# Eight block products against seven for the gates of a mixer block, with the operands kept as sums of blocks

## The chip, the cores and the metric

One core of a Trainium2 chip runs the whole program. The metric is the device time of one execution in microseconds: 1794.1 us is the median of three runs of the kernel before (1793.95, 1794.10 and 1797.32).

## The reference

The input x has 1024 tokens of width 1024. The first block normalizes it and projects it by one weight matrix `w_in`; the last 2048 columns of the product are the logits of two gates.

```
u = rms_norm(h, g_mix)
z = u @ w_in                      # 1024 x 1024 by 1024 x 4360
q_a, k_a, v_a, q_b, k_b, v_b, f_b, gate_logits = split(z)
y_a = sliding_window_attention(q_a, k_a, v_a, sinks) @ w_br_swa
y_b = forgetting_attention(q_b, k_b, v_b, f_b + b_forget) @ w_br_fox
gates = sigmoid(gate_logits).reshape(B, S, 2, 1024)
h = h + (gates[:, :, 0] * y_a + gates[:, :, 1] * y_b) @ w_mix_out
```

An MLP of width 4096, a gated projection and a second block (a pooling mixer) follow. All of it is computed to float32 accuracy: every operand of a matmul is kept as two parts, high and low, and a product is three matmuls (high x high, high x low, low x high).

## The kernel before, in words

The order of the work is written out by hand for each engine: `tensor` (TensorE, L613), `scalar` (ScalarE, L984), `vector` (VectorE, L1374), `gpsimd` (L1941) and `sync` (SyncE, L2049), which issues every DMA. Each is a queue in order; they meet in semaphores.

**Operands.** The normalized input stands in columns as UH and UL (high, low; 1024 tokens, eight slices of 128 of the width). The weights come as loads of 256 rows by 512 columns (0.5 MB) in a ring of six slots (`ring`, L147; `fetch`, L2052; `fetch_after`, L2060). ScalarE copies a load to its high part, VectorE subtracts it for the low part, in place of the raw one (`split_to`, L991 and L1381). Both have to be done before TensorE's products of that load (`products`, L638).

**First stage.** TensorE makes the queries of the window attention (qa), keys and values of it (misc), then the queries (qb) and the keys (kb) of the forgetting attention, in `projected` (L720, L1065, L1484). Each of the two goes in two halves of four PSUM banks with 96 matmuls of 512 columns. A finished tile is copied by ScalarE and reduced by VectorE into one of four buffers STG (`spill`, L1009, L1409, L2070) and stored to DRAM. Between qb and kb stands a short sum over the forget gates: VectorE copies its result (L1493), TensorE turns it (L739), ScalarE negates it, and the products of kb take a bank after that.

**Gates.** Four slabs `S_gt` (L193) of 512 columns, each in four column groups j and two token halves h, with eight slices k: 4 x 4 x 2 x 8 x 3 = 768 matmuls (L780). Between the slices, at 128 steps (8 for each s, j), the 16 windows of the sliding window attention are carried out by a list of due times, `window_events` (L281), cut into steps at L308: a window starts every 6.75 steps; its scores, its bias and maximum, its exponentials, its norm (GpSimd), its turns and its products with the values follow at fixed distances. All engines run through the same list. ScalarE copies each gate tile into one of two buffers GST, which is stored (L2145) to the scratch `gates_d`. The splits of the next slab stand at j == 3 in the same loops (L1107, L1540).

**Afterwards.** The values of the forgetting attention are projected (S_vb, tokens 0 to 3, then 4 to 7 with the first events of the heads in between); eight heads follow by a list of due times (`head_events`, L372, cut at L401; step 8 of the list holds 672 of them). Last, per column group j, the two branches are multiplied with their weights, the gates are fetched (`fetch_gates`, L2215), ScalarE applies the sigmoid (L1180), and VectorE multiplies. The MLP already works with seven block products instead of eight, in its own stage.

## Time and profile before

| | |
|---|---|
| median of three runs | 1794.1 us |
| the profiled execution, its time | 1796.0 us |
| its span in the trace | 1794.2 us |
| TensorE busy | 1756.0 us (98%), 8533 matmuls |
| VectorE, ScalarE, GpSimd busy | 1026.9, 671.0, 265.8 us |
| DMA | 215.65 MB, mean 120 GB/s |
| the gates' stage | about 183.4 to 407.5 us of the span |

Matmuls are pipelined and the end of each is modelled, so that a busy share of 98% says that TensorE seldom stood still, and the distance between the starts of neighbouring matmuls, not their duration, says what one costs. A row of the waits gives the time that an engine stood idle before an instruction and what released it: in total, how many times, the longest. In the rows of windows the columns are the stretch and its length, then busy time and number of instructions of PE, PEld, DVE, ACT and POOL, then the clock granted to TensorE, the busy share of the DMA engines and the GB/s that they moved.

### The profile page before, as it was taken

What the parts mean: (1) busy time and instruction counts of PE and PEld (TensorE: products, weight loads), DVE (VectorE), ACT (ScalarE), POOL (GpSimd) and SP (SyncE); (2) the same over time, 40 slices, a digit from 0 to 9 for tenths busy, and PEclk for the clock granted to TensorE, in tenths of its full rate; (3) what the DMA queues carried; (4) which work ended last, traced back from release to release, by engine and by line L of the source; (5) the groups of instructions that cost most, each with busy time, mean ns of one, the idle gap of its engine ahead of it and who ended that gap; (6) DMA issues with size and microseconds to landing.
All of it is one profiled execution on the core that took longest, in us unless ns stands there. A gap on an engine that the chain in (4) does not pass through costs nothing.

```text
span 1794.2 us, 21080 instructions
## 1 busy us (share of the span) xinstructions
PE 1756.0 (98%) x8533; PEld 1478.0 (82%) x8533; DVE 1026.9 (57%) x1377; ACT 671.0 (37%) x1049; POOL 265.8 (15%) x350
## 2 busy tenths in 40 slices
PE   7999999999999999999999999999999999999998
PEld 7888888888899888887888888888887788888886
DVE  5432244432897444489847966984887256445423
ACT  5322244442798331453223323323344244222212
POOL 2000021210786224100000000000002132000101
PEclk9999999999999999999999999999999999999999
DMA  5433524214661454184272256227211112211222
GB/s 178 136 115 133 176 83 129 83 59 113 170 143 35 153 201 151 47 293 165 71 275 101 94 183 239 89 77 288 86 47 36 56 62 100 65 53 42 74 114 94
DMA packets 107600, 215.65 MB, mean 120 GB/s; under 512 B 7984, under 2 KB 28016, under 8 KB 105072
## 3 DMA queue, kind: packets, MB, share of 16 engines
q1 hardware_dynamic: 107504, 214.31, 35.9%
q8 instruction: 67, 1.10, 0.3%
q14 instruction: 29, 0.24, 0.0%
HBM read 170.21 MB, written 44.07 MB: 119 GB/s over the span
## 4 chain that ended last, share of the span: by engine, by line
PE 85%; DVE 6%; DMA 2%; ACT 2%; POOL 2%; issue 1%; SPq 1%; POOLq 0%; ACTq 0%; DVEq 0%
PE PS L649 16%; PE PS L651 16%; PE PS L650 16%; PE PS L883 10%; PE PS L885 10%; PE PS L884 10%; PE PS L625 3%; DVE WB L1705 1%; PE PS L798 1%; DVE PFL L1379 1%; PE PS L753 1%; POOL TF L1990 1%; DMA kb_scratch<-STG 1%; SPq L2084 1%; DMA KO<-kb_scratch 1%
## 5 line engine op out<-in xcount | busy, mean ns | idle before, releaser
L649 PE MATMUL PS<-UH,RHL 128*128 128x512 f32 (+1 forms) x768 | 293.7, 382 | 4.5 <-DVE UL L1379 2.6
L651 PE MATMUL PS<-UH,RHL 128*128 128x512 f32 (+1 forms) x768 | 290.0, 378 | 0.0
L650 PE MATMUL PS<-UL,RHL 128*128 128x512 f32 (+1 forms) x768 | 289.8, 377 | 0.0
L989 ACT ACTIVATE WH<-WB 128x2048 fp32r<-128x2048 f32 x56 | 107.3, 1916 | 295.2 <-PE PS L885 239.7
L1379 DVE TENSOR_TENSOR WB<-WB,WH 128x2048 fp32r<-128x2048 f32 x56 | 128.2, 2289 | 99.7 <-ACT WH L989 99.7
L883 PE MATMUL PS<-WH,AH 128*128 128x512 f32 x448 | 175.1, 391 | 4.0 <-DVE H L1666 2.3
L883 PE MATMUL PS<-AH,WH 128*128 128x512 f32 x448 | 174.6, 390 | 0.0
L884 PE MATMUL PS<-WB,AH 128*128 128x512 f32 x448 | 174.4, 389 | 0.0
L885 PE MATMUL PS<-WH,AL 128*128 128x512 f32 x448 | 174.4, 389 | 0.0
L885 PE MATMUL PS<-AH,WB 128*128 128x512 f32 x448 | 174.3, 389 | 0.0
L884 PE MATMUL PS<-AL,WH 128*128 128x512 f32 x448 | 174.3, 389 | 0.0
L649 PEld LDWEIGHTS PS<-UH,RHL 128*128 128x128 f32 x768 | 145.4, 189 | 30.7 <-issue 4.7
L1379 DVE TENSOR_TENSOR RHL<-RAW,RHL 128x1024 fp32r<-128x1024 f32 (+3 forms) x89 | 114.5, 1303 | 95.9 <-ACT RHL L989 95.6
L651 PEld LDWEIGHTS PS<-UH,RHL 128*128 128x128 f32 x768 | 145.3, 189 | 26.9
L650 PEld LDWEIGHTS PS<-UL,RHL 128*128 128x128 f32 x768 | 145.4, 189 | 24.7
L1946 POOL TENSOR_SCALAR SM<-SM 128x1 f32<-128x1 f32 x48 | 22.7, 473 | 808.4 <-ACT SQ L1000 652.2
L989 ACT ACTIVATE RHL<-RAW 128x1024 fp32r<-128x1024 f32 (+3 forms) x89 | 89.3, 1026 | 135.6 <-DMA RAW<-in_w_in 34.4
L649 PE MATMUL PS<-RHL,UH 128*128 128x512 f32 x320 | 125.8, 393 | 0.9 <-ACT GST L989 0.9
L651 PE MATMUL PS<-RHL,UL 128*128 128x512 f32 x320 | 124.7, 390 | 0.0
L650 PE MATMUL PS<-RHL,UH 128*128 128x512 f32 x320 | 124.6, 389 | 0.0
L883 PEld LDWEIGHTS PS<-WH,AH 128*128 128x128 f32 x448 | 84.1, 188 | 22.9 <-DVE H L1666 3.6
L885 PEld LDWEIGHTS PS<-WH,AL 128*128 128x128 f32 x448 | 84.1, 188 | 17.7
(219 smaller groups left out, 3247.8 us busy)
## 6 DMA issues: line engine op xcount, KB each, us to landing
WB<-in_w_ff SPq DMA_DIRECT2D x32, 1024.0 KB, 9.4
AH<-uf_scratch SPq DMA_DIRECT2D x21, 1024.0 KB, 5.3
AL<-uf_scratch SPq DMA_DIRECT2D x21, 1024.0 KB, 7.4
RAW<-in_w_in SPq DMA_DIRECT2D x32, 512.0 KB, 3.8
H<-in_x SPq DMA_DIRECT2D x16, 512.0 KB, 9.7
gates_scratch<-GST SPq DMA_DIRECT2D x32, 256.0 KB, 2.2
G<-gates_scratch SPq DMA_DIRECT2D x32, 256.0 KB, 3.0
RAW<-in_pool_in_w SPq DMA_DIRECT2D x16, 512.0 KB, 3.4
```

The source lines that it names most:

```text
L625: ins = pe.transpose(PS[:, b, P * n:P * n + P], src, ident)
L649: pe.matmul(o_ap, sh, mh, start=first, stop=False)
L650: pe.matmul(o_ap, sh, ml, start=False, stop=False)
L651: ins = pe.matmul(o_ap, sl, mh, start=False, stop=last)
L753: ins = pe.matmul(PS[:, b, 256 * x:256 * x + 256], QS[:, 2 * r + x, P * n:P * n + P], KD[:, g, part, s0:s0 + 256], start=(part == 0), stop ...
L798: pe.matmul(PS[:, sb + ch, 0:w], q[:, P * t:P * t + P], kk[:, part, w * ch:w * ch + w], start=(part == 0), stop=(part == 1 and ch < nb - 1))
L883: pe.matmul(bank(b), sh[:, q], mh, start=(k == 0 and kind.fresh), stop=False, skip_group_check=True)
L884: pe.matmul(bank(b), sh[:, q], ml, start=False, stop=False, skip_group_check=True)
L885: ins = pe.matmul(bank(b), sl[:, q], mh, start=False, stop=(k == 3), skip_group_check=True)
L989: return act.activation(dst, src, ACT.Copy, **more)
L1379: return dve.tensor_tensor(dst, src, high.bitcast(F32), ALU.subtract)
L1946: pool.tensor_scalar(rms[:, t:t + 1], ssq[:, t:t + 1], 1.0 / D, EPS, ALU.mult, ALU.add).then_inc(*meaned.up(s, t))
```

## The change: what it does

For each gate (a unit u, 1024 columns) the weight block W (1024 x 1024) is cut into A11, A12, A21, A22 (512 x 512), the tokens' form U into B11 to B22. Sums S1 to S4 of the A blocks and T1 to T4 of the B blocks are formed, and seven products of a wide form by a token form take the place of eight. Products 6, 7 and 3 go on in the PSUM banks of those before them.

```diff
-        S_gt = [slab512(w_in, 0, 2312 + 512 * j) for j in range(4)]
-                at_ = 10 + 6.75 * i + 1.5 * (i // NT)
+                at_ = 10 + 5.55 * i + 3 * (i // NT)
-                    found += [(at_ + 8.5 + 2.75 * k, "turn", i, k), (at_ + 10.5 + 2.5 * k, "values", i, k)]
-                found.append((at_ + 14.5, "sum", i, 0))
+                    found += [(at_ + 8.5 + 2.25 * k, "turn", i, k), (at_ + 12 + 2.25 * k, "values", i, k)]
+                found.append((at_ + 15.5, "sum", i, 0))
-        swa_steps = steps_of(SWA, list(range(128)) + [1e9])
+        swa_steps = steps_of(SWA, list(range(112)) + [1e9])
+        g_order = [(0, p) for p in (2, 1, 6, 7, 5, 3, 4)] + [(1, p) for p in (1, 6, 7, 2, 5, 3, 4)]
+        g_goes_on = (6, 7, 3)
+        g_wide = {1: "A11", 2: "A12", 3: "S4", 4: "A22", 5: "S1", 6: "S2", 7: "S3"}
+        g_tokens = {1: "B11", 2: "B21", 3: "B22", 4: "T4", 5: "T1", 6: "T2", 7: "T3"}
+        TH = block("TH", OX + 32 * K, F32R)
+        t_order = ["T2", "T3", "T1", "T4"]
+        gate_of = {(0, 0): (1, 2, ALU.add), (0, 1): (6, 3, ALU.add), (1, 0): (7, 4, ALU.subtract), (1, 1): (7, 5, ALU.add)}
```

TensorE, the gates' stage (before: one call of `products` for each s, j):

```diff
+            for n in g_steps:
+                fresh = g_order[n][1] not in g_goes_on
+                (mh, ml), wl = g_side(n), g_form(n)[1]
+                for s in range(4):
+                    q = slice(P * s, P * s + P)
+                    take(s, *gate_copied.of(n, s))
+                    on.wait_ge(*gw_low.of(n, 1))
+                    if n >= 2:
+                        on.wait_ge(*ug_in[n % 2].of(n, 1))
+                    for k in range(4):
+                        wh = g_high(n)[:, k, q]
+                        pe.matmul(bank(s), wh, mh[:, k, :], start=(k == 0 and fresh), stop=False, skip_group_check=True)
+                        pe.matmul(bank(s), wh, ml[:, k, :], start=False, stop=False, skip_group_check=True)
+                        ins = pe.matmul(bank(s), wl[:, k, q], mh[:, k, :], start=False, stop=(k == 3), skip_group_check=True)
+                        if k == 1:
+                            windows(8 * n + 2 * s)
+                    ins.then_inc(*gate_sum.up(n, s))
+                    windows(8 * n + 2 * s + 1)
```

ScalarE (first stage, then the gates' stage):

```diff
+            def turned_high(name):
+                on.wait_ge(*t_sum.of("T4"))
+                if t_order.index(name):
+                    on.wait_ge(*t_out.of(t_order[t_order.index(name) - 1], 1))
+                copy(TH, TU[:, t_place[name], :, :]).then_inc(*t_high.up(name))
+            turned_high("T2")
+            turned_high("T3")
+            projected("qb", 0)
+            split_to(S_qb.idx[-1] + 4)
+            turned_high("T1")
+            projected("qb", 1)
             on.wait_ge(*c_turned.of())
             copy(CT[0:64, :], PS[0:64, 1, 0:P], scale=-1.0).then_inc(*c_negated.up())
+            turned_high("T4")
+            projected("kb", 0)
+            gate_high(0, 0)
+            gate_high(0, 1)
+            projected("kb", 1)
...
+            for n in g_steps:
+                for s in range(4):
+                    if n < 13 and s < 2:
+                        gate_high(n + 1, s)
...
+                    on.wait_ge(*gate_sum.of(n, s))
+                    on.wait_ge(*(gate_out[s].of(n - 1, s) if n else t_out.all()))
+                    copy(GST[s][:, :], bank(s)).then_inc(*gate_copied.up(n, s))
```

VectorE: four sums high + low of the B blocks after `split_to(S_qa.idx[-1] + 4)`, two differences before the keys' low parts, two after the values of the window attention; `turned_low` of T2, T3, T1, T4 at the places where ScalarE has the high parts; `gate_low` in halves of 1024 columns at k 1 and 3 of each step; `gate_wide_sum` (S1, S3, S2, S4) once for each unit. In the heads' list:

```diff
             def heads_due(step):
-                for v in fox_steps[step]:
+                for n, v in enumerate(fox_steps[step]):
                     head(*v, step)
+                    if step == 8 and n in (20, 40):
+                        split_to(S_vb.idx[-1] + 2 + n // 20)
```

and at the end `gates_of(j, hf)`, one sum of two fetched products of 128 x 1024 for each of the 16 (j, hf), ahead of the sigmoid, the products fetched into buffers GX of their own.

SyncE: the eight parts of B11 to B22 are stored (2 MB for each block), then those of T1 to T4; the weights' blocks come as eight loads of 1 MB instead of 16 of 0.5 MB; from step 2 on each step's token form is loaded (2 MB) during the step before; B12, B22, B21 and B11 are loaded again for the values' projection, whose token halves change places; 56 tiles of gates are stored instead of 32, 64 fetched instead of 32. The store of B21 and those of T2, T3 stand ahead of qb's first spills, loads 13 and 14 behind them:

```diff
             fetch_after(S_ms)
+            store_block("B21")
+            store_turned("T2")
+            store_turned("T3")
             for v in spills[8:12]:
                 spill(v)
-            fetch_after(S_qb)
+            fetch(S_kb.idx[2], S_kb.idx[3])
+            store_turned("T1")
+            on.wait_ge(*used[S_qb.idx[3]])
+            gate_block(0, "A12")
+            gate_block(0, "A11")
             for v in spills[12:16]:
                 spill(v)
```

## Rows read from the trace of the kernel before

**Rows 1.** The page: span, TensorE's share, DMA traffic

```profile
span 1794.2 us, 21080 instructions
PE 1756.0 (98%) x8533; PEld 1478.0 (82%) x8533; DVE 1026.9 (57%) x1377; ACT 671.0 (37%) x1049; POOL 265.8 (15%) x350
...
DMA packets 107600, 215.65 MB, mean 120 GB/s; under 512 B 7984, under 2 KB 28016, under 8 KB 105072
```

**Rows 2.** The page, chain that ended last, share of the span by engine

```profile
PE 85%; DVE 6%; DMA 2%; ACT 2%; POOL 2%; issue 1%; SPq 1%; POOLq 0%; ACTq 0%; DVEq 0%
```

**Rows 3.** Windows: gates, heads, branches; a stretch of stores

```profile
183.40:407.50 224.10, 219.64 (x1079) 182.29 (x1077) 86.42 (x255) 97.05 (x256) 35.83 (x48) 1.00 0.34 106
456.00:582.00 126.00, 122.89 (x907) 116.79 (x906) 110.20 (x273) 111.69 (x253) 98.36 (x150) 0.99 0.50 114
582.00:672.00 90.00, 90.00 (x398) 74.44 (x397) 40.03 (x56) 34.29 (x40) 20.39 (x16) 1.00 0.50 172
70.00:74.00 4.00, 4.00 (x19) 3.24 (x18) 0.00 (x0) 0.00 (x0) 0.00 (x0) 1.00 1.02 387
```

**Rows 4.** Waits of 184 to 408 us: TensorE's

```profile
PE PS L753 <- DMA QS<-qa_scratch: 1.8, 1, 1.8
PE PS L768 <- DVE PRL L1379: 1.5, 1, 1.5
...
PE PS L649 <- ACT GST L989: 0.9, 1, 0.9
```

**Rows 5.** Timeline of TensorE: first and 48th gate matmul; around the forget sum

```profile
183.80 0.39 PE L649 MATMUL PS<-UH,RHL 128*128 128x512 f32 x1
...
194.46 0.39 PE L651 MATMUL PS<-UH,RHL 128*128 128x512 f32 x1
...
137.02 0.39 PE L651 MATMUL PS<-UH,RHL 128*128 128x512 f32 x1
...
139.50 0.27 PE L739 MATMUL PS<-CST,SM 128*64 128x128 f32 x1 [0.41 <-DVE SM L1493]
140.13 0.50 PE L649 MATMUL PS<-UH,RHL 128*128 128x512 f32 x1 [0.36 <-ACT CT L989]
```

**Rows 6.** Groups by line and form: splits, sums and copies by width

```profile
L989 ACT ACTIVATE WH<-WB 128x2048 fp32r<-128x2048 f32 x56 | 107.3, 1916 | 295.2 <-PE PS L885 239.7 <-DVE WB L1705 55.5
L1379 DVE TENSOR_TENSOR RHL<-RAW,RHL 128x1024 fp32r<-128x1024 f32 x82 | 109.2, 1348 | 89.9 <-ACT RHL L989 89.6
L989 ACT ACTIVATE RHL<-RAW 128x1024 fp32r<-128x1024 f32 x82 | 84.9, 1053 | 128.8 <-DMA RAW<-in_w_in 27.5 <-DMA RAW<-in_pool_out_w 25.7 <-DMA RAW<-in_w_mix_out 25.2
...
L1705 DVE TENSOR_TENSOR WB<-WB,WB 128x2048 f32<-128x2048 f32 x28 | 64.0, 2286 | 0.4
...
L989 ACT ACTIVATE GST<-PS 128x512 f32<-128x512 f32 x32 | 18.1, 594 | 20.3 <-PE PS L651 19.6
```

**Rows 7.** Timeline of ScalarE and VectorE in the first stage

```profile
113.64 2.64 ACT L989 ACTIVATE STG<-PS 128x512 fp32r<-128x512 f32 x4 [14.58 <-PE PS L651]
...
61.48 1.22 DVE L1379 TENSOR_TENSOR RHL<-RAW,RHL 128x1024 fp32r<-128x1024 f32 x1 [5.25 <-ACT RHL L989]
66.20 2.73 DVE L1412 SCALAR_TENSOR_TENSOR STG<-PS,STG 128x512 fp32r<-128x512 f32 x4 [3.50 <-ACT STG L989]
80.53 5.73 DVE L1379 TENSOR_TENSOR KD<-PS,KD 64x512 fp32r<-64x512 f32 x8 [11.59 <-ACT KD L989]
...
99.47 1.22 DVE L1379 TENSOR_TENSOR RHL<-RAW,RHL 128x1024 fp32r<-128x1024 f32 x1
...
139.13 0.23 DVE L1493 COPY SM<-PS 128x64 f32<-128x64 f32 x1 [0.36 <-PE PS L735]
```

**Rows 8.** DMA issues: number, size, median from issue to landing

```profile
uf_scratch<-AH SPq DMA_DIRECT2D x7, 1024.0 KB, 5.1
uf_scratch<-AL SPq DMA_DIRECT2D x7, 1024.0 KB, 7.5
```

**Rows 9.** The chain in order of time: a late landing

```profile
191.16 11.18 DMA kb_scratch<-STG
```

**Rows 10.** Timeline of TensorE at the second head's first scores

```profile
460.26 1.83 PE L798 MATMUL PS<-KO,QO 128*128 128x448 f32 x4 [1.95 <-DMA KO<-kb_scratch]
```

More of the change, by code:

```diff
@@ new lines, in build, with g_form @@
+        g_spot = []
+        for m, dt in enumerate((F32, F32R)):
+            spot = {f"R{n}": block(f"GR{n}{m}", 8 * K * n, dt) for n in range(6)}
+            for n, (off, j) in {"a": (0, 0), "b": (32 * K, 0), "c": (0, 1), "d": (32 * K, 1)}.items():
+                spot[n] = quarter(f"G{n}{m}", OU + off, j, 1, dt)
+            g_spot.append(spot)
+        def g_form(n):
+            place = g_place[g_order[n][0]][g_wide[g_order[n][1]]]
+            return g_spot[0][place], g_spot[1][place if n else "R0"]
@@ L721, in projected @@
                 for j0 in (0, 2):
-                    gr = [(j, h) for h in range(2) for j in (j0, j0 + 1)]
+                    gr = [v[1:] for v in spills if v[0] == name][2 * j0:2 * j0 + 4]
                     bs = [2 * j0 + n for n in range(4)]
@@ new lines, in gate_low @@
+            def gate_low(n, m):
+                if n:
+                    on.wait_ge(*gw_sum.of(g_order[n][0], "S4"))
+                else:
+                    on.wait_ge(*used[S_kb.idx[1]])
+                on.wait_ge(*gw_high.of(n, m))
+                rows = slice(2 * m, 2 * m + 2)
+                less(g_form(n)[1][:, rows, :], g_form(n)[0][:, rows, :], g_high(n)[:, rows, :]).then_inc(*gw_low.up(n, m))
+            turned_low("T2")
+            turned_low("T3")
+            projected("qb", 0)
@@ L1492, in vector @@
+            split_to(S_qb.idx[-1] + 4)
+            turned_low("T1")
+            projected("qb", 1)
             on.wait_ge(*c_sum.of())
             dve.tensor_copy(C, PS[:, 0, 0:64]).then_inc(*c_copied.up())
-            projected("kb", S_kb)
+            turned_low("T4")
+            projected("kb", 0)
+            gate_low(0, 0)
+            gate_low(0, 1)
+            for name in ("S1", "S3", "S2"):
+                gate_wide_sum(0, name)
+            projected("kb", 1)
+            gate_wide_sum(0, "S4")
@@ L1560, in head @@
                         if f_slot(h, u) == 6:
-                            on.wait_ge(*gate_out[0].all())
-                            on.wait_ge(*gate_out[1].all())
+                            for s in gate_out:
+                                on.wait_ge(*s.all())
                         if f_slot(h, u) == 4:
@@ L2129, in sync, with load_side @@
                 spill(v)
[L2132 to L2140 removed]
+            def load_side(n, m):
+                name = g_tokens[g_order[n][1]]
+                sp.dma_start(g_side(n)[m].bitcast(F32), ug_d[name][m].rearrange("p (k c) -> p k c", k=4)).then_inc(
+                    *ug_in[n % 2].up(n, m))
@@ new lines, in load_again @@
+            def load_again(name):
+                j, h = u_blocks[name]
+                for m, v in enumerate(u_quarter(j, h)):
+                    sp.dma_start(v.bitcast(F32), ug_d[name][m].rearrange("p (k c) -> p k c", k=4)).then_inc(*u_again[h].up(name, m))
+            for n in g_steps:
+                u, p = g_order[n]
+                for s in range(4):
+                    if s < 2 and 1 <= n < 13:
+                        load_side(n + 1, s)
+                    if s == 2 and n in (1, 2, 3):
+                        gate_block(1, {1: "A21", 2: "A11", 3: "A12"}[n])
+                    if s == 3 and n == 1:
+                        gate_block(1, "A22")
+                    if s == 2 and n == 12:
+                        load_again("B12")
+                    if s == 3 and n == 12:
+                        load_again("B22")
+                    if s == 1 and n == 13:
+                        load_again("B21")
+                    if (n, s) == (0, 1):
+                        for v in spill_out:
+                            on.wait_ge(*v.all())
+                        sp.dma_start(BIAS[:, :, :], A["c_bias"]).then_inc(*bias_in.up())
+                    for step in (8 * n + 2 * s, 8 * n + 2 * s + 1):
+                        if ("queries", NT - 1, 0) in swa_steps[step]:
@@ L2170, in head_queries @@
                 elif h == 2:
-                    on.wait_ge(*gate_out[0].all())
-                    on.wait_ge(*gate_out[1].all())
+                    for s in gate_out:
+                        on.wait_ge(*s.all())
                     on.wait_ge(*f_turned.of(0, 2, 2))
```

298 lines of the change are left out of this document (191 added, 107 removed).

## The prediction

> **What bounds the kernel now.** I read the page first, then the chain, then the gates' stage by windows, waits and timeline. The page shows TensorE busy for 98% of the span [rows 1], and 85% of the chain that ended last is TensorE's [rows 2]. So the kernel is bound by the number of its matmuls, and an edit is worth what it takes from TensorE's queue less the waits that it brings. What one matmul costs is the distance between starts: from 183.80 to 194.46 us lie 48 of them, 47 distances, 0.2268 us each, at a granted clock of 1.00, the upper level of 2.4 GHz [rows 3, 5]. The 390 ns durations overlap and are no price.
>
> The gates' stage takes 224.1 us, in which VectorE is busy for 86.4 and ScalarE for 97.0 [rows 3]. 768 gate matmuls take 174.2 us of it, the windows' own work and small gaps the other 50. TensorE's waits there are few: 1.8 us for the second queries, 1.5 for a low part, 0.9 for a gate tile [rows 4].
>
> **What it removes.** By the code the gates take 14 products x 4 tiles x 4 slices x 3 = 672 matmuls of the same form after, 768 before. 96 x 0.2268 = **21.8 us less**, all on the path. The windows' matmuls stay.
>
> The Trainium skill ("TensorE: Matmul & The Clock Gate", section "Wait — 56ns, not 53.3ns?") puts such a matmul at 215.7 ns; these rows show 226.8. By the page the edit would save 20.7 us, 1.1 less. The row decides.
>
> **The gates' stage on the other engines.** ScalarE loses 16 splits of 1.053 us (16.8) and gains 26 half high parts of the same width (27.4) and 24 gate tiles of 0.594 (14.3) [rows 6]: 97 + 25 = 122 us. VectorE loses 16 splits of 1.348 (21.6), gains 26 half low parts (35.0) and four sums of 2.286 (9.1): 86 + 23 = 109 us. The stage would last 202 us, so they are busy for 60% and 54%; the rest is slack, but both are queues in order. A window gets 5.55 steps instead of 6.75, yet the steps are 1.80 us long instead of 1.75, and the distance from scores to first turn stays at 8.5 steps. It shrinks between turns (2.25 steps, 4.0 us, for a turn's copy, low part and whatever stands ahead, at most a half of 1.35 us or a sum of 2.3) and between a window's sum and the next values (3.6 us instead of 4.8). Second queries: from scores of window 7 to those of window 8 it was 8 steps, 14.0 us, and is 9 steps, 16.2 us, with a 1 MB token load ahead in the queue (2.7 us at 387 GB/s [rows 3]): the 1.8 us stay about as they are. I take **0** for the change in waits, with -4 (all that rows 4 show gone) and +8 (half a microsecond for each of 16 windows) as bounds.
>
> **The turned forms in the query projection.** Sixteen more instructions stand in queues that feed the spills. I follow them through the rows.
> - VectorE's last split there ends at 62.7; four sums of 2.286 take it to 71.8, so the spills of 66.2 leave at 74.6, then two differences to 79.1, before the keys' low parts at 80.5 [rows 6, 7]. PSUM banks 0 to 3 are asked for again only at about 80. Cost nothing; without that idle time 13.7 us of VectorE would stand ahead of the keys.
> - T2 and T4 (4.6 us) go ahead of the forget gates' chain. The split of load 10, at 99.5, moves to 104.1 and ends at 105.3. qb's second half ends with the matmul at 137.02, each half takes 96 x 0.2268 = 21.8 us, so its first starts at 93.7 and wants that load six slices on, at 110.0. Nothing.
> - T2: high part to 105.6 (1.916), low part to 107.9, stored as 2 MB, whose second half lands 7.5 us after an issue 0.5 us later [rows 8]: 115.9. There is one buffer TH, so **ScalarE waits** for this landing before T3's high part, and qb's first four copies (before at 113.6 [rows 7]) stand behind: T3 high to 117.8, copies to 120.4; VectorE has T3's low part at 120.1 and the spills at 122.9.
> - SyncE issues T3's store at 120.2, four spills, then loads 13 and 14. They share one queue: 2.1 + 2.1 + 1.05 MB at 387 GB/s [rows 3] are 13.6 us from about 121.1; with 1 us to land, load 14 is there at 135.7. Its split on ScalarE ends at 136.8, T1's high part at 138.7, VectorE's T1 low part at 141.0, its four spills at 143.7. Only behind them stands the copy of the forget sums, at 139.13 before [rows 5, 7]; TensorE's turn and all of kb wait for it. **+4.7 us.** Ends: 0 (shorter landings would hide it), and +12, if two of the landings on that way take 11.2 us as one store behind traffic did [rows 9] instead of 7.5, and the queue half as long again.
> - T4 and all stores after it have kb's 44 us, and the weights' blocks for step 0 are asked for when kb's second half frees its loads. The bias lands before window 0's, since the last spills no longer stand behind 2 MB of queries. Nothing.
>
> The Trainium skill ("DMA: Bandwidth & Descriptors", section "Specifications") puts a core's limit to HBM at about 358 GB/s, below the 387 that the rows show for stores. By the page the 5.25 MB would take 14.7 us and the wait be 5.8 instead of 4.7. The row decides.
>
> **Traffic as a whole.** 8 MB of B blocks and 8 of T stored, 24 of token forms and 8 of B loaded, 6 of gates out and 8 in: 62 MB on 216 [rows 1], about 157 GB/s in the mean. A step of 14.4 us carries 3 MB, 9 us' worth at 387, and its loads are asked for over ten microseconds ahead. Nothing.
>
> **Values, heads, branches.** Step 13 splits two of the values' four loads, the others come 4 us after the gates' end and are wanted at 10.9. In the heads VectorE and ScalarE are busy for 110 and 112 of 126 us [rows 3], and two splits (2 x 1.053, 2 x 1.348) now stand in the list's step 8. The first falls where TensorE waits for keys anyway, 1.95 us [rows 10]; the second is on queues with a tenth of slack. Between 0 and 5 (both in full with the landing behind the keys' traffic), I take **+1.5**, nearest to one split. In the branches VectorE gets 16 sums of 1.3 us, 21 us on 40 busy in 90 per half [rows 3], and the products are fetched a column group ahead. Nothing; without that prefetch, 3 to 4 us for each of eight groups would show.
>
> **Sum.** -21.8 + 4.7 + 0 + 1.5 = -15.6 us. Against the profiled execution, 1796.0 (span 1794.2 and 1.8 around it), that is 1780.4; it stood 1.9 above the median of 1794.1, so I say **1778.5 us**.
>
> **The rivals.**
> - *The turned forms hide.* Landings as short as the 5.1 us of the first store of a pair [rows 8] let T3 go earlier, and load 14 come in time; the shorter list removes a wait of rows 4. -21.8, +0 to 1: about 1773. For it: ScalarE stood idle for 14.6 us ahead of the copies at 113.6 [rows 7]. Against it: one buffer and three stores in a row.
> - *The stores hold on longer.* As above with +12: 1786. For it: the 11.2 us of rows 9; from 68 to 140 us some 25 MB pass (8 of B, 6 of T, 6 of spills, 2.5 of loads, 2 of blocks), 340 GB/s of the 387.
> - *The saved matmuls don't all count*, since the windows' chain sets the length of the denser stage: 8 to 10 us given back, 1788. For it: 1.5 us for PRL [rows 4] with 6.75 steps. Against it: slack of 40%.
> - *Slower*, one mechanism: at each of the 30 turns ScalarE or VectorE holds a half part or gate tile ahead of the copy, and TensorE waits for the values' operand. 0.8 us each is +24 us, 1802; it decides from 15.6 / 30 = 0.5 us each on. Against it: before, with a split of 1.05 and 1.35 in the same place, this wait appears once.
> - *It doesn't do what it says*: the sum of products is exact by the code and TensorE's path is one queue, so the 96 matmuls must be missing; I give this no share of its own.
>
> **How the numbers follow.** The forecast (1775 to 1782) has 0.45, hidden forms 0.17, long stores 0.18, a denser stage 0.09, slower 0.07; 0.04 is for what I don't see. Below 1770 lies little (it needs -24); above 1790 lie the slower case and part of the denser one, so 1770 to 1790 leaves about 2 in 10 out at most. All but the last cases lie under 1790.5: 0.87 for faster by over 0.2% (3.6 us, what a measurement of this kernel can tell), 0.06 within, 0.07 slower.
>
> **What would show it.** 8437 matmuls; the gates' stage at 202 us, distances still 0.227; ScalarE idle from about 106 to 116 behind the store of T2; the copy at L1493's place at about 144, with TensorE idle 4 to 6 us before kb; VectorE's and ScalarE's share in the gates at 54 and 60%. The forecast is wrong if TensorE's waits in the gates pass 10 us in total, or if kb starts at 140 or after 150.

## The result and the profile after

The changed kernel takes **1788.2 us**, median of five runs (1786.79 to 1789.73), beside 1794.1 us for the kernel before in the same session (1793.33 to 1797.32). The ratio is 0.9959 with a 95% interval from 0.9948 to 0.9970: faster by 5.9 us, where 15.6 were forecast. The time lies above the forecast's 1775 to 1782 us, though inside the wider 1770 to 1790, and little over a third of the saving that the sum promised is there. The profiled execution took 1788.2 us, with a span of 1786.4.

The page of the changed kernel, beside [rows 1, 2]:

```profile
span 1786.4 us, 21129 instructions
PE 1738.9 (97%) x8437; PEld 1461.0 (82%) x8437; DVE 1121.7 (63%) x1425; ACT 700.6 (39%) x1089; POOL 268.1 (15%) x350
...
DMA packets 137811, 280.69 MB, mean 157 GB/s; under 512 B 9520, under 2 KB 29552, under 8 KB 134256
...
PE 82%; DVE 7%; ACT 3%; DMA 2%; issue 2%; POOL 2%; SPq 1%; POOLq 0%; ACTq 0%; DVEq 0%
```

The 96 matmuls are gone (8437 for 8533), the traffic grew by 65.0 MB (62 were worked out), and three hundredths of the chain went from TensorE to others. That is where to look: which waits took their place. The stretches of the same kernel, as windows, beside [rows 3] (columns as there), with two short ones behind pauses of TensorE, and the start of the heads in the kernel before (459.60) and the changed one (443.80):

```profile
185.00:390.60 205.60, 200.78 (x993) 165.69 (x991) 112.36 (x275) 121.45 (x293) 40.34 (x48) 1.00 0.77 269
440.00:569.00 129.00, 121.70 (x898) 115.17 (x897) 110.70 (x273) 112.04 (x253) 98.35 (x150) 0.99 0.51 107
141.40:145.40 4.00, 4.00 (x9) 3.13 (x10) 0.00 (x0) 0.00 (x0) 0.00 (x0) 0.50 0.99 302
587.50:590.50 3.00, 3.00 (x9) 2.35 (x8) 2.98 (x4) 2.52 (x3) 0.08 (x1) 0.50 0.59 204
...
459.60:463.20 3.60, 2.94 (x11) 2.82 (x12) 1.20 (x2) 0.33 (x3) 1.39 (x3) 0.53 1.07 336
443.80:447.20 3.40, 2.90 (x9) 2.35 (x9) 0.00 (x0) 1.02 (x2) 0.87 (x3) 0.51 1.02 198
```

The gates' stage has shrunk to 205.6 us (202 forecast), and VectorE's 55% and ScalarE's 59% in it are the shares forecast. The heads have grown from 126 us to about 129. The rows at 141 and 587 us are new: 4 and 3 us in which the granted clock was 0.50, 1.2 GHz, with TensorE busy throughout. The last two rows show such a stretch at the start of the heads in both kernels (0.53 and 0.51), so that one is no loss of the change.

**A table of stretches.** For a change that acts in one third of the program the total is a poor instrument, so every profile was cut at the same six points, each the start of one instruction. Q: from qb's last product to kb's first (the forget sums lie between). G: from there to the values' first product (kb and the gates). V: to the second head's first scores. H: to the start of the heads' last low part. B: to the MLP's first product (branches and mixing). R: to the end.

```
                                    Q       G      V       H       B       R
before                            3.11  267.51  52.62  120.75  172.31  1040.9
changed                           5.54  249.93  52.50  125.53  176.37  1040.7
changed, second profile           5.44  250.61  51.27  124.50  176.99  1040.8
changed, forecast                 7.8   245.7   52.6   122.3   172.3   1040.9
```

The forecast line is the before line with the prediction's terms: +4.7 in Q, -21.8 in G, +1.5 in V and H. So three things went wrong: G is 4 to 5 us longer than the forecast, V and H together 1 to 3, B 4 to 5; Q is 2.3 shorter. Ahead of Q the two profiles of the changed kernel began 1.2 us earlier and 0.8 us later than the one of before, which I take for scatter: in the profiles of all the runs below this point lies between 136.6 and 138.1 us, in the kernel before at 137.0.

### The profile page after: what moved, and what is told of

Same layout as the page of the kernel before. It is cut to its first block, busy times and chain, and to the rows that moved or that the text cites. A ratio compares the mean times of both kernels' runs of the same rounds, so it can differ in the third digit from the quotient of the medians.

```text
span 1786.4 us, 21129 instructions
## 1 busy us (share of the span) xinstructions
PE 1738.9 (97%) x8437; PEld 1461.0 (82%) x8437; DVE 1121.7 (63%) x1425; ACT 700.6 (39%) x1089; POOL 268.1 (15%) x350
## 4 chain that ended last, share of the span: by engine, by line
PE 82%; DVE 7%; ACT 3%; DMA 2%; issue 2%; POOL 2%; SPq 1%; POOLq 0%; ACTq 0%; DVEq 0%
PE PS L710 13%; PE PS L711 13%; PE PS L712 13%; PE PS L955 10%; PE PS L956 10%; PE PS L957 10%; PE PS L686 3%; PE PS L847 2%; PE PS L849 2%; PE PS L848 2%; DVE WB L1871 1%; POOL TF L2156 1%; DMA RAW<-in_w_br_swa 1%; PE PS L869 1%; PE PS L814 1%
## 5 line engine op out<-in xcount | busy, mean ns | idle before, releaser
L710 PE MATMUL PS<-UH,RHL 128*128 128x512 f32 (+1 forms) x512 | 191.5, 374 | 4.3 <-DVE UL L1476 2.4
L712 PE MATMUL PS<-UH,RHL 128*128 128x512 f32 (+1 forms) x512 | 190.1, 371 | 0.0
L711 PE MATMUL PS<-UL,RHL 128*128 128x512 f32 (+1 forms) x512 | 190.0, 371 | 0.0
L1476 DVE TENSOR_TENSOR RHL<-RAW,RHL 128x1024 fp32r<-128x1024 f32 (+3 forms) x73 | 101.8, 1417 | 68.9 <-ACT RHL L1061 68.5
L1061 ACT ACTIVATE RHL<-RAW 128x1024 fp32r<-128x1024 f32 (+3 forms) x73 | 72.4, 1020 | 126.3 <-DMA RAW<-in_pool_out_w 25.5
L710 PEld LDWEIGHTS PS<-UH,RHL 128*128 128x128 f32 x512 | 97.1, 190 | 22.3 <-issue 4.6
L711 PEld LDWEIGHTS PS<-UL,RHL 128*128 128x128 f32 x512 | 97.1, 190 | 16.4
L712 PEld LDWEIGHTS PS<-UH,RHL 128*128 128x128 f32 x512 | 97.0, 189 | 16.5
L956 PEld LDWEIGHTS PS<-AL,WH 128*128 128x128 f32 x448 | 84.1, 188 | 17.5
```

Of the source, the lines that this page charges most:

```text
L710: pe.matmul(o_ap, sh, mh, start=first, stop=False)
L711: pe.matmul(o_ap, sh, ml, start=False, stop=False)
L712: ins = pe.matmul(o_ap, sl, mh, start=False, stop=last)
L956: pe.matmul(bank(b), sh[:, q], ml, start=False, stop=False, skip_group_check=True)
L1061: return act.activation(dst, src, ACT.Copy, **more)
L1476: return dve.tensor_tensor(dst, src, high.bitcast(F32), ALU.subtract)
```

## What stands at each loss in the trace

**Around the forget sums**, beside [rows 5, 7]. VectorE's timeline of the changed kernel:

```profile
102.83 1.22 DVE L1476 TENSOR_TENSOR RHL<-RAW,RHL 128x1024 fp32r<-128x1024 f32 x1
...
114.94 2.29 DVE L1476 TENSOR_TENSOR TUL<-TU,TH 128x2048 fp32r<-128x2048 f32 x1 [8.39 <-ACT TH L1061]
...
132.57 2.53 DVE L1476 TENSOR_TENSOR RHL<-RAW,RHL 128x1024 fp32r<-128x1024 f32 x2 [10.67 <-ACT RHL L1061]
135.68 2.29 DVE L1476 TENSOR_TENSOR TUL<-TU,TH 128x2048 fp32r<-128x2048 f32 x1 [0.58 <-ACT TH L1061]
137.89 2.48 DVE L1509 SCALAR_TENSOR_TENSOR STG<-PS,STG 128x512 fp32r<-128x512 f32 x4
140.28 0.21 DVE L1631 COPY SM<-PS 128x64 f32<-128x64 f32 x1
```

and TensorE's:

```profile
140.64 0.39 PE L800 MATMUL PS<-CST,SM 128*64 128x128 f32 x1 [2.71 <-DVE SM L1631]
141.40 0.79 PE L710 MATMUL PS<-UH,RHL 128*128 128x512 f32 x1 [0.36 <-ACT CT L1061]
141.99 0.63 PE L711 MATMUL PS<-UL,RHL 128*128 128x512 f32 x1
142.41 0.63 PE L712 MATMUL PS<-UH,RHL 128*128 128x512 f32 x1
```

The order of events is the predicted one, three microseconds earlier (1.2 of them because everything ahead of Q was): T3's high part waits for T2's store, the splits of loads 13 and 14 for their landing, and T1's low part and the spills stand ahead of the copy. TensorE waits 2.7 us instead of 0.4. What was not predicted are the starts behind it: 141.99, 142.41: 0.43 us apart instead of 0.227. Eleven matmuls go like that, at 0.2 us more each.

**At the start of the heads**, beside [rows 10]. Rows of TensorE, then of ScalarE, then of the chain:

```profile
443.83 1.83 PE L869 MATMUL PS<-KO,QO 128*128 128x448 f32 x4 [1.84 <-DMA KO<-kb_scratch]
...
449.15 0.66 PE L686 MATMUL PS<-CST,TF 128*128 128x128 f32 x4 [2.42 <-DVE PFL L1476]
...
455.26 0.97 PE L869 MATMUL PS<-KO,QO 128*128 128x384 f32 x4 [1.86 <-DVE SM L1721]
```

```profile
446.18 1.06 ACT L1061 ACTIVATE RHL<-RAW 128x1024 fp32r<-128x1024 f32 x1 [3.28 <-DMA RAW<-in_w_br_swa]
...
451.76 1.05 ACT L1061 ACTIVATE RHL<-RAW 128x1024 fp32r<-128x1024 f32 x1
```

```profile
433.74 12.42 DMA RAW<-in_w_br_swa
```

The first split of the list's step 8 holds ScalarE until its load lands, 12.4 us after the issue; two waits of TensorE follow, one behind each split. In the second profile the first came again (2.71 us), the second didn't.

**At the start of the branches.** VectorE:

```profile
576.61 1.23 DVE L1770 TENSOR_TENSOR G<-GX,GX 128x1024 f32<-128x1024 f32 x1 [5.97 <-DMA GX<-gates_scratch]
579.43 1.23 DVE L1770 TENSOR_TENSOR G<-GX,GX 128x1024 f32<-128x1024 f32 x1 [1.59 <-DMA GX<-gates_scratch]
...
582.93 1.48 DVE L1770 TENSOR_TENSOR G<-GX,GX 128x1024 f32<-128x1024 f32 x1 [0.96 <-DMA GX<-gates_scratch]
584.34 0.68 DVE L1476 TENSOR_TENSOR UL<-Y,UH 128x512 fp32r<-128x512 f32 x1
...
585.54 0.67 DVE L1786 TENSOR_TENSOR Y<-PS,G 128x512 f32<-128x512 f32 x1
```

```profile
586.36 0.47 PE L710 MATMUL PS<-OBH,RHL 128*128 128x512 f32 x1 [2.23 <-DVE Y L1786]
```

The first fetch is asked for at 570.8, when the heads are over. Both sums for column group 0, then one for group 1, which waits for its own transfer, stand ahead of the second half's products, and TensorE waits 2.2 us for a bank.

**In the gates' stage**, all of TensorE's waits, beside [rows 4] and one more of the kernel before:

```profile
PE PS L686 <- DVE PRL L1476: 3.3, 4, 1.6
PE PS L829 <- DVE OA L1680: 0.8, 2, 0.4
PE PS L814 <- DMA QS<-qa_scratch: 0.6, 1, 0.6
PE PS L710 <- ACT GST L1061: 0.5, 1, 0.5
```

```profile
PE PS L625 <- POOL T L1965: 0.4, 1, 0.4
```

5.2 us where it was 4.6. The three large ones for a turn's low part lie at 262, 282 and 288 us, in the steps in which VectorE makes the second gate's weight sums.

## The experiments

All ratios are to the kernel before, run beside them; 0.001 is 1.8 us. The intervals of the ratios are about 0.0013 to either side, so the stretches of the profile carry the finer readings.

**First halves and sums of the branches, first try.**

```diff
-                    if j < 7:
+                    if 1 <= j < 7:
                         gates_of(j + 1, hf)
...
+                if j == 0:
+                    gates_of(1, 0)
+                    gates_of(1, 1)
```

> Changed kernel with one edit in VectorE's queue: for column group 1 the two sums of the gates' products stand behind both halves of column group 0 instead of between them. Theory A (the sum of group 1 stood in the queue waiting for its transfer, 0.96 us, and took 1.48, ahead of the second half of group 0; TensorE idled 2.2 us at 586.4 and its granted clock fell to 0.53 for 3 us): TensorE's wait before the mixing of group 0's second half falls below 0.5 us, the clock stays at 1.00 in 586 to 592, and the time is 3 to 4.5 us below the changed kernel's, 1784 to 1785. Rival B (the added sums' work and the fetch of twice as many bytes are what costs, wherever they stand): the wait only moves to group 1, time within 1 us of 1788.2.

Ratio 0.9965 (0.9952 to 0.9977): no gain. TensorE still waited 1.97 us:

```profile
587.28 0.47 PE L710 MATMUL PS<-OBH,RHL 128*128 128x512 f32 x1 [1.97 <-DVE Y L1786]
```

The edit only put another waiter in the sum's place: half 0's low part waited 2.07 us for ScalarE's high part, ahead of half 1. Theory A as stated fell, and the later sums cost 1.7 us more at 613. B rose to 178.39.

**Splits later in the heads' list**

```diff
-                    if step == 8 and n in (20, 40):
-                        split_to(S_vb.idx[-1] + 2 + n // 20)
+                    if step == 8 and n in (100, 140):
+                        split_to(S_vb.idx[-1] + 3 + (n == 140))
```

> Changed kernel with the two splits of the values' last loads in step 8 of the heads' list put behind event 100 and 140 instead of 20 and 40, on ScalarE and VectorE alike; loads are issued as before. Theory A (the first split holds both queues while its load lands, 12.4 us from the issue, until 446.2, and TensorE idles 2.4 and 1.9 us behind it at a lower clock): heads' end comes 4 to 5 us earlier after the gates' end (from 178.0 to about 173.5 us), time 1783 to 1784.5. Rival B (the heads are slower because the traffic of the values' loads and of the token forms delays the keys and queries of heads 0 and 1): waits for the keys stay, the end moves by less than 1.5 us, time 1787 to 1788.5. Rival C (the two splits cost their own work on full queues wherever they stand): gain 0 to 2 us, the idle time shows up further down.

Ratio 0.9954 (0.9941 to 0.9966). H was 125.81, no better. The first ten microseconds of the heads now ran as before the change, and the waits had moved along with the splits, which had nothing to wait for any more:

```profile
463.27 1.09 PE L869 MATMUL PS<-KE,QE 128*128 128x448 f32 x4 [2.49 <-DVE SM L1721]
...
472.36 0.66 PE L686 MATMUL PS<-CST,TF 128*128 128x128 f32 x4 [1.18 <-DVE PFL L1476]
```

So my theory of the landing fell and rival C held: in this place too the two splits cost TensorE 3.7 us of waits, where their copies and low parts in series are 4.6.

**Third form later** (T3 behind the split of the keys' fifth load, T1 behind the forget sums)

> Changed kernel with one of the three stored token forms less ahead of the keys: the order of T3, T1, T4 stays, but T3 stands where T1 stood (behind the split of the keys' fifth load) and T1 goes with T4 behind the forget sums. Theory A (the wait of 2.7 us for the copy of the forget sums comes from the forms' stores and copies in front of it): the wait returns to about 0.4 us, time 2.0 to 2.5 us less, about 1786. Rival B (the wait comes from the landing of the fifth load behind the denser traffic, whatever the forms' place): the wait stays above 2 us and the time within 0.5 us. Rival C: the later T1 and T4 delay the window stage's first load or copies (GST waits for the stores) by more than is gained: time 0 to 3 us above 1788.2.

Ratio 0.9957 (0.9945 to 0.9970). Q fell to 3.12, as before the change, and G rose to 253.76: rival C. The last stores now reached into the gates, where a gate tile's copy waits for them, and TensorE behind it (the granted clock was 0.50 for 3.4 us behind that wait):

```profile
204.39 0.60 ACT L1061 ACTIVATE GST<-PS 128x512 f32<-128x512 f32 x1 [5.10 <-DMA gates_scratch<-GST]
```

```profile
211.35 0.77 PE L847 MATMUL PS<-UH,GR 128*128 128x512 f32 x1 [4.50 <-DVE Ga L1476]
```

**Gate parts in quarters** (28 more instructions on each of the two engines)

> Changed kernel with the gate weights' high and low parts made in four pieces of 512 columns each (0.59 and 0.69 us) instead of two of 1024 (1.05 and 1.22), one per step of the list. Theory A (the gates' stage lost 3 to 4 us against the sum because halves of 1.05 and 1.22 us stand ahead of the turns' copies and low parts: TensorE waited 3.3 us for PRL before against none, at most 1.6 at once): the waits for PRL fall to about 1 us, stage 2 us shorter, time about 1786. Rival B (the waits come from where the list's due times put turn and values, 2.25 steps apart, not from the halves): the waits stay at 3 us and the added fixed cost (26 more instructions on each engine, 0.1 to 0.15 us each) makes nothing or up to 1 us more.

Ratio 0.9952 (0.9938 to 0.9965); G 250.87, the waits for low parts still 3 us (0.63, 0.90, 0.31, 1.11). Rival B, as far as it says that it isn't the halves.

**First halves, second try**

```diff
                 if j == 0:
+                    y_products(0, 0)
+                    y_products(0, 1)
+                    gates_of(1, 0)
+                    y_lower(0, 0)
+                    y_lower(0, 1)
+                    gates_of(1, 1)
```

> Changed kernel; in VectorE's queue both halves of column group 0 are multiplied right after their gates' sums, then the first sum of group 1, then the two low parts of group 0, then the second sum of group 1. In the run with only the sums moved, the low part of half 0 stood in the same place and waited 2.07 us for ScalarE, so TensorE still idled 1.97 us. Theory A (whatever stands between the two halves in the queue delays TensorE; the gates arrive in time): second half is done at about 12.5 us after the first fetch instead of 15.4, TensorE's wait there falls under 0.3 us, its clock stays at 1.00 behind it, the stretch from the heads' last low part to the MLP's first high part falls from 200.3 to about 197 us. Rival B (the landing of the gates' products, 5.8 us instead of 4.0, and the two added sums of 1.24 us are what is late, whatever the order): the wait stays at 1.5 to 2 us.

Ratio 0.9940 (0.9924 to 0.9956). B fell to 173.30, a microsecond above before. The second half was done at 582.5 instead of 586.2, the wait was gone and the clock stayed up (window behind it):

```profile
586.00:591.00 5.00, 5.00 (x24) 4.14 (x23) 3.85 (x6) 2.18 (x3) 1.29 (x1) 1.00 0.94 282
```

Theory A; the loss in B was an order in VectorE's queue. Of what is left, 0.8 is a wait for a split at 606.

**Loads swapped**, so that the two splits can stand beside the values' products again:

```diff
-            return ... (i - first + 2) % NRING
+            return ... (0, 1, 4, 5, 2, 3, 0, 1, 4, 5, 2, 3, 0, 1, 2, 3)[i - first - 4]
-                    fetch(S_vb.idx[3] + {1: 5, 3: 6, 5: 3, 7: 4}[k])
+                    fetch(S_vb.idx[3] + {1: 3, 3: 4, 5: 5, 7: 6}[k])
```

> Changed kernel; the four loads behind the values' are asked for in the order in which they are used (slots of the ring swapped), and the two splits of step 8 of the heads stand again beside the values' products, as in the kernel before. Theory A (a split in the heads' list costs TensorE both its copy and its low part, about 2.4 us each wherever it stands, as the run with later splits showed: 2.5 and 1.8): the stretch from the first keys to the last low part falls from 125.5 to 120.7-121.2 us, total 4 to 5 us less. Rival B (the splits now wait in front of the values' copies for loads that land too late, 8 to 12 us from their issue): the values' stretch of 52.5 us grows by 2 to 4 us and takes most of the gain back.

Ratio 0.9949 (0.9934 to 0.9964). H fell to 119.36, the values' stretch stayed at 52.0: theory A, and rival B is out. H even falls 1.4 us under the kernel before. That goes with the clock: from 436 to 470 us it stayed at 1.00 here, where both kernels have their slow stretch, so I estimate the splits' part of the 6.2 us at 4.8. By the ratios the gain is 1.8 us of the 4 to 5 expected. Two new waits took 3 us of it back, 2.17 at the start of the branches and 2.08 at 697, where the third load of the second mixing slab is now asked for later; B was 179.60.

**The copy ahead of T1's low part**

```diff
-            turned_low("T1")
             projected("qb", 1)
             on.wait_ge(*c_sum.of())
             dve.tensor_copy(C, PS[:, 0, 0:64]).then_inc(*c_copied.up())
+            turned_low("T1")
             turned_low("T4")
```

> Changed kernel; T1's high and low part and its store stand behind qb's second spills, and the copy of the forget sums ahead of the low part. Theory A (the copy waits for T1's low part of 2.3 us ahead of it, and TensorE's idle time of 4.4 us brings the lower clock for 3 us of keys' products): distance from qb's last product to kb's first falls from 5.5 to 3.1 us, no slow products behind it, and since T4 is stored only some 4 us later no wait appears at the first windows; 4 to 4.5 us less in all. Rival B (as with the third form later, the stores run into the kept bias: TensorE waits at about 206 us): the stretch from the keys' first product to the values' grows from 249.9 by 3 us or more and the total stays within 1.5 us.

Ratio 0.9936 (0.9921 to 0.9951). Q 3.11, G 248.99, and no slow products at 141: theory A. A 3.0 us wait at the start of the branches (B 178.36), with the clock at 0.50 for 6.8 us around it, kept it from showing more.

**Two parts tried on the kernel before.** First the two splits alone, moved from the values' products into step 8:

> Kernel before with one part of the change alone: the third and fourth split of the loads behind the values' leave the values' products and stand behind events 20 and 40 of step 8 of the heads' list, on both engines; the loads are asked for as before, so they have long landed. Theory A (a split costs its copy and low part in series in the heads): 4 to 5 us slower than the kernel before, ratio 1.0025, heads' stretch 120.75 to about 125.3 us. Rival B (the 4.8 us in the changed kernel came from the late landing and the traffic): under 1 us slower.

Ratio 1.0020 (1.0010 to 1.0029), H 124.19 for 120.75. The loads had landed long before, and two waits stand in the trace that the kernel before doesn't have:

```profile
462.95 0.66 PE L625 MATMUL PS<-CST,TF 128*128 128x128 f32 x4 [0.84 <-DVE PFL L1381]
...
469.05 0.96 PE L798 MATMUL PS<-KO,QO 128*128 128x384 f32 x4 [1.87 <-DVE SM L1571]
```

Both kernels have one slow stretch of 3.4 us in the heads, so the clock doesn't make the difference. Theory A's mechanism, at 3.1 to 3.4 us instead of the 4 to 5 that I had said. What the changed kernel shows beyond that (2.42 for 0.84 in the first wait) isn't explained by the late landing alone: with later splits, which waited for no landing, H stayed at 125.81. Its cause is open.

Then the late copy alone: `dve.tensor_tensor(DM[:, :, :], half, half, ALU.add)`, a sum into an unused tile, ahead of it.

> Kernel before, with one sum of 2.29 us (128x2048) into an unused tile put ahead of the copy of the forget sums on VectorE, so that the copy comes 2.3 us later; nothing else. Theory A (such a pause also brings the lower clock behind it, as seen in the changed kernel: 8 to 13 matmuls of the keys at 0.43 us): distance from qb's last product to kb's first 3.1 to about 5.4 us, granted clock below 0.9 for 3 us behind it, 3.7 to 4.7 us more in all. Rival B (the pause costs its own 2.3 us alone, the lower clock of the changed kernel has another cause): clock 1.00, 2.0 to 2.6 us more.

Ratio 1.0018 (1.0008 to 1.0027), so 3.2 us from 2.3 us of work; Q 5.31 (+2.2) and G 269.45 (+1.9). The window behind the pause, and the next:

```profile
143.50:147.50 4.00, 4.00 (x12) 3.09 (x12) 0.00 (x0) 0.00 (x0) 0.00 (x0) 0.57 0.95 367
147.50:151.00 3.50, 3.50 (x17) 2.88 (x16) 0.00 (x0) 0.00 (x0) 0.00 (x0) 1.00 0.00 0
```

By the stretches theory A holds: the pause nearly doubles its price, without any of the change's traffic or forms. The 1.9 us in G are a little uncertain, since G was 0.6 longer in the run before this one too, where nothing was changed in it; seven whole distances of 0.43 us make 1.4 by themselves. The total says a little less than A's range (its interval reaches from 1.4 to 4.8 us) and can't decide; the window's clock can.

**The gates' stage: what makes the turns wait.**

> Changed kernel with the four sums of the second gate's weights (2.3 to 2.7 us each on VectorE, in steps 4 to 6 of the gates) made in two halves of about 1.2 us at successive steps of the list. In the changed kernel all three waits of TensorE for a turn's low part of over 0.5 us (1.57, 0.81, 0.64) lie from 262 to 288 us, in just those steps. Theory A (the whole sums push the bias and the low parts): these waits fall from 3.0 to under 1 us, the stretch from the keys' first product to the values' from 249.9 to about 248, total 2 us less. Rival B (due times, not sums): waits stay at 2.5 to 3 us, total within 0.7 us.

Ratio 0.9965 (0.9953 to 0.9977). The waits for low parts hardly fell, to 3.1 us (1.86 and 0.63 the longest), as rival B says. The halves still filled successive steps up to the bias that the windows' exponentials wait for, which I take for the reason; the next run is the test. G rose to 252.76, with a wait of 1.8 us for the second queries and a slow stretch behind it.

```diff
+                    halves = {35: ("S1", 0), 37: ("S1", 1), 40: ("S3", 0), 42: ("S3", 1), 44: ("S2", 0), 46: ("S2", 1),
+                              48: ("S4", 0), 49: ("S4", 1)}
```

> Changed kernel; the four sums of the second gate's weights in eight halves at steps 35, 37, 40, 42, 44, 46, 48, 49 of the list, where no bias follows directly (they stood in whole at 37, 39, 45, 49). Theory A (the sums ahead of a window's bias at 39 and 45 make its exponentials and so the turns' copies late: 1.6 us at 262): the waits for turns' low parts fall from 3.1 to under 1.2 us and the keys-to-values stretch, 249.9 to 250.6 in two profiles, to about 248.5. Rival B (in the denser list the turns of two windows follow each other 4 us apart, sums or not): the waits stay at 2.5 us or more. The wait for the second queries, 0.5 to 1.8 us over the profiles, is left out of the comparison.

```profile
PE PS L814 <- DMA QS<-qa_scratch: 1.9, 1, 1.9
PE PS L829 <- DVE OA L1684: 1.3, 3, 0.5
PE PS L686 <- DVE PRL L1476: 1.2, 2, 0.6
```

Of 3.3 us 1.2 are left; G 249.18 in spite of 1.3 more for the queries. Theory A; in the run before it was the places of the halves that kept the waits. With the turns further apart instead:

> Changed kernel; the two turns of a window 2.75 steps apart instead of 2.25 (as before the change) and its values 2.5; everything else as it is. Theory A (the sums are the cause): waits for the turns' low parts stay between 262 and 288 us, 2 to 3 us. Rival B (the distance of the turns is the cause): they fall under 1 us and the stretch to about 248.

```profile
PE PS L829 <- DVE OA L1680: 3.4, 4, 2.0
PE PS L686 <- DVE PRL L1476: 1.5, 2, 0.8
```

The waits for low parts fall to 1.5, which neither theory said, but those for the values (L829) take their place, and both together grow from 4.1 to 4.9; G 249.67. Rival B's gain isn't there. Each of these two was executed once (1787.82 and 1789.76 us), so that only their stretches are used.

**Edits together, and the changed kernel again.**

> The changed kernel itself on this chip, as the measure for the other runs of this call: ratio 0.996 within 0.001; each stretch (keys to values 249.9, values 52.5, heads 125.5) within 0.7 us of the first profile; the pauses of 4.4 us at 136 and 2.6 us at 584 us and the slow clock behind both come again.

Ratio 0.9955 (0.9942 to 0.9969); the pauses and slow stretches came again, and the second profile stands in the table above. H and V each missed their 0.7 by a little (1.0 and 1.2), which shows how far such stretches scatter: the keys of the first heads land when they land.

> Changed kernel with two edits together: the first halves of the branches multiplied one after the other, and the copy of the forget sums ahead of T1's low part. Alone they took 3.4 and 4.1 us off the changed kernel by their ratios (0.9940 and 0.9936 to 0.9959), the second although TensorE then idled 2.95 us at the start of the branches. Theory A (each removes a pause of TensorE and the slow clock behind it, in different places): the gains add to 7 to 8.5 us, ratio 0.9915, no granted clock below 0.9 from 100 to 700 us. Rival B (in both the pause is only pushed on to the next late thing): ratio 0.993 or above, and a new wait of over 2 us elsewhere.

Ratio 0.9929 (0.9915 to 0.9942), 1783.16 us. Q 3.29, G 248.17, B 173.76, and no slow stretch at 141 or 587; but V and H were 178.3 together, a little above what the changed kernel shows (175.8, 178.0), with this wait for 2.42 and a granted clock of 0.50 for 3.4 us:

```profile
446.28 1.03 PE L686 MATMUL PS<-CST,TF 128*128 128x128 f32 x4 [3.73 <-DVE PFL L1476]
```

So 5 us came of the 7 to 8.5, and the ratio lies nearer to rival B's 0.993 than to theory A's 0.9915. In their own places both pauses stay away together; a third place, at the first split, took some back, as rival B has it.

> As the run with two edits, and with the four loads behind the values' swapped so that two splits leave the heads' list. Alone this took 6.2 us out of the heads' stretch and gave 2.2 us (and the slow clock) back at the start of the branches and 2.1 us at 695 us, where the second mixing slab's third load is asked for later. Theory A: the start of the branches is cured by the first edit, so 4 to 5 us more than the two edits gain, less about 3 us for the wait at 695 us: ratio 0.990 to 0.991. Rival B (the branches' gates now come late whatever the order, since the heads end earlier): ratio 0.9915 or above, wait of 2 us for the first products.

Ratio 0.9921 (0.9908 to 0.9935), 1781.97 us. H 119.41 as alone; B 177.01, with the 2.0 us wait at 692. Between the two readings: the first products didn't wait, so rival B's mechanism is out, yet the gain over two edits was 1.4 us. G was 1.8 longer than with two edits, 1.6 of it eight slow matmuls behind a short pause (last section).

> The three edits together with the placed half sums. Theory A (the pauses are independent): the waits for the turns' low parts fall by 1.9 us as they did alone, so 1 to 2 us under the run with three edits, ratio 0.991 to 0.9915. Rival B (what is gained there is lost again at the second queries, whose wait was 1.9 us in the one look): ratio 0.992 or above.

Ratio 0.9917 (0.9903 to 0.9930), **1779.39 us** beside 1794.84, the fastest version and faster than both kernels. The ratio lies between the two readings, and against the three edits (0.9921) the totals can't tell. The stretches can: the turns' low parts were waited for 0.6 us, the second queries 1.2 for 0.5, and the values' first product, behind kb's at 141.12, stands here:

```profile
386.80 0.47 PE L710 MATMUL PS<-RHL,UH 128*128 128x512 f32 x1 [0.54 <-ACT GST L1061]
```

So G was 245.68, the 245.7 of the forecast line and 4.3 less than with three edits; 1.6 of that is the clock, which stayed up behind the forget sums here. Theory A for the larger part; rival B's wait took 0.7 back.

```
                              ratio      Q       G      V       H       B
splits in heads, on before    1.0020   3.11  268.10  52.28  124.19  172.26
late copy, on before          1.0018   5.31  269.45  51.88  121.02  172.26
first halves, 2nd try         0.9940   5.39  249.93  51.50  124.55  173.30
loads swapped                 0.9949   5.39  250.36  52.03  119.36  179.60
copy first                    0.9936   3.11  248.99  51.15  124.43  178.36
two edits                     0.9929   3.29  248.17  52.46  125.88  173.76
three edits                   0.9921   3.11  249.96  52.85  119.41  177.01
four edits                    0.9917   3.12  245.68  52.37  119.40  176.59
```

## Why the prediction missed

**The removed matmuls (-21.8): right.** Count and spacing came as said, and in the fourfold edit G is 21.8 us shorter than before. The gain exists in full; in the changed kernel it was given back to waits and to the clock, in G itself and in other stages.

**The forget sums (+4.7): the size right, for a reason half missing.** The steps in the queues were the right ones, each some 3 us early (T3's high part at 113.0 for 115.9, the copy at 140.3 for 143.7), so the pause is 2.3 to 2.4 us (Q). The clock behind it, of which the prediction says nothing, costs about 2 (eleven matmuls at 0.2, eight in the second profile, and up to 1.9 in G of the late copy alone). That the sum of 4.3 came near 4.7 is luck: two errors cancel.

**The gates' waits (0): off by 2 to 3.** G is 4.2 above the sum (4.9 in the second profile), about 2 of it the clock just named. What is new among the waits is 3.3 us for low parts at the weight sums, which I had booked as 9.1 us of VectorE's work and placed "ahead of a turn", without following which window event stands behind each. Other waits fell, so that TensorE's waits together rose by only 0.6 us in the first profile (2.1 in the second); the last microsecond or so of the first isn't accounted for. All of it lies inside the bounds of -4 and +8.

**The heads (+1.5): the first failing step.** "The second is on queues with a tenth of slack" argued from busy shares of 87 and 89%. In a stage where ScalarE and VectorE work for TensorE in turn, their idle time is spent waiting for each other and doesn't absorb a split. Moved alone on the kernel before, the two cost 3.4 in H; in the changed kernel V and H together rose by 2.4 to 4.7 (H alone by 3.8 and 4.8), and what it has beyond the 3.4 is open. The bound of 5, "both in full with the landing", was the better value.

**The branches (0): the second failing step**, the term that was mis-sized most: 4.1 and 4.7 us. "The products are fetched a column group ahead" holds for seven groups of eight. The first has no group before it: its fetch waits for the end of the heads, brings twice the tiles, and the two sums and the next group's sum go into the queue ahead of the second half. The second try shows that all but 1 us of it was this order.

Term by term, in the two profiles of the changed kernel: Q +2.4 and +2.3, G -17.6 and -16.9, V -0.1 and -1.4, H +4.8 and +3.8, B +4.1 and +4.7, R -0.2 and -0.1, together -6.6 and -7.6. With the chance shift ahead of Q, -1.2 and +0.8, these are the spans' -7.8 and -6.8; the medians say -5.9.

Of the rivals none is what happened. The "denser stage" came nearest in time (1788), by chance: its stage gave back 2 to 3 us, not 8 to 10. What was missing among them is a rival for the places where a stage begins: there nothing has been fetched ahead yet.

Open: what the heads lose beyond the splits' own price; why the run with three edits, with a pause as short as before the change, still met the slow clock (last section), and how much of the values' and heads' scatter of 2 to 3 us comes from landings alone. Loads swapped without the wait at 692 was not tried, since another tile takes up that slot.

## What to carry to other kernels

A busy share tells nothing of slack in a stage where two engines work in turn on one chain: price an instruction added there as if nothing hid it, until a trace says otherwise (here 4.8 us of splits cost 3.4). When work is moved out of one stage, look at the beginning of every stage behind it, where no prefetch covers the first transfer, and write down the queue order up to the first product. Price a new pause of TensorE ahead of dense products at about twice its length until a trace says otherwise (2.2 us cost some 4 here, though not in every place), and cut profiles into stretches to see gains that the total hides.

## What the runs showed of the hardware

On the kernel before, 2.2 us more of pause ahead of the keys' products cost 4.1 in the stretches: the granted clock was at the lower level, 1.2 GHz, for 3 to 5 us of the products behind it, with TensorE busy all along. At that level the starts are 0.43 us apart for 512 columns. The Trainium skill ("TensorE: Matmul & The Clock Gate", section "Wait — 56ns, not 53.3ns?") puts such a matmul on the slow clock at 426.7 ns, and these rows agree; at the upper level the distance here stays 226.8 where the page has 215.7.

The drop isn't tied to the pause's length alone. Ahead of the keys it came in all eleven profiles that have a wait of 2.6 to 3.1 us there. At the start of the branches it came behind waits of 2.2 and 2.9 us (the changed kernel, twice) and 2.0 (first halves, first try), but not behind 2.6 (third form later) or 2.2 (loads swapped). The fourfold edit kept its clock behind this wait:

```profile
690.21 0.50 PE L710 MATMUL PS<-RHL,UH 128*128 128x512 f32 x1 [2.13 <-DVE RHL L1474]
```

```profile
690.00:694.00 4.00, 3.79 (x16) 3.11 (x17) 3.15 (x6) 0.82 (x1) 0.00 (x0) 1.00 0.02 4
```

And the three edits had the same short wait of 0.41 us at 139 as the kernel before and the fourfold edit, and this window behind it, where those two have 1.00:

```profile
141.00:144.40 3.40, 3.40 (x9) 2.65 (x8) 0.78 (x1) 0.00 (x0) 0.00 (x0) 0.51 1.03 307
```

In these microseconds TensorE had gone through fourteen narrow matmuls and a turn (columns 56 and 128). The kernel before went through the same at 1.00.
